# Two of five expert lanes run their experts from few tokens to many

### Which function is being tuned?

```python
_, idx = lax.top_k(jnp.where(expert_mask, sel, -jnp.inf), TOP_K)      # 8 of 64 per token
wts = jnp.take_along_axis(scores, idx, axis=-1)
wts = wts / (wts.sum(-1, keepdims=True) + 1e-20) * ROUTED_SCALE
...
def expert_block(args):
    tok, w, e = args
    xb = h_pad[tok]
    return swiglu(xb, w_gate[e], w_up[e], w_down[e]) * w[:, None]
...
return (routed + shared).reshape(b, n, d)
```

### Which lines change?

In lanes 1 and 3 an expert's first turn becomes the lane's length, less the expert's own blocks, less its old first turn; so the order within those lanes is the reverse. The lane's length, which was worked out later for `laneend`, is now worked out first.

```diff
+        length, turned_, swap = (cols[:, 9 + i:10 + i] for i in range(3))
...
+            link(dve.tensor_scalar(turned_, lane_, 1.0, None, ALU.is_equal))
+            link(dve.scalar_tensor_tensor(turned_, lane_, 3.0, turned_, ALU.is_equal, ALU.add))
             dve.wait_ge(sort_done, 2)
...
             link(dve.tensor_reduce(lane0, cuts, AX, ALU.max))
+            link(dve.tensor_tensor(above, above, below_sum, ALU.add))
+            link(dve.tensor_reduce(length, above, AX, ALU.min))
+            link(dve.tensor_tensor(length, length, total, ALU.min))
+            link(dve.tensor_tensor(length, length, lane0, ALU.subtract))
             link(dve.tensor_tensor(first_col, start_, lane0, ALU.subtract))
+            link(dve.tensor_tensor(swap, length, nf[:, NE:NE + 1], ALU.subtract))
+            link(dve.scalar_tensor_tensor(swap, first_col, -2.0, swap, ALU.mult, ALU.add))
+            link(dve.scalar_tensor_tensor(first_col, swap, turned_, first_col, ALU.mult, ALU.add))
...
             link(dve.tensor_tensor(end_col, first_col, nf[:, NE:NE + 1], ALU.add))
...
-            link(dve.tensor_tensor(above, above, below_sum, ALU.add))
-            link(dve.tensor_reduce(laneend, above, AX, ALU.min))
-            link(dve.tensor_tensor(laneend, laneend, total, ALU.min))
-            link(dve.tensor_tensor(laneend, laneend, lane0, ALU.subtract))
-            link(dve.tensor_tensor(laneend, laneend, end_col, ALU.is_gt))
+            link(dve.tensor_tensor(laneend, length, end_col, ALU.is_gt))
```

### Where does the old version spend its time?

How to read it: one execution, slowest core, us unless ns; L and a number is a source line. 1 busy time by engine, 2 the same in 40 slices (tenths; PEclk the granted TensorE clock), 3 DMA queues, 4 the chain that set the end, 5 groups by cost and what they waited for, 6 DMA issues and landing times.

```text
span 1180.0 us, 21472 instructions
## 1 busy us (share of the span) xinstructions
PE 1078.1 (91%) x6192; PEld 570.4 (48%) x6193; DVE 380.2 (32%) x966; ACT 270.8 (23%) x676; POOL 426.7 (36%) x476
## 2 busy tenths in 40 slices
PE   3799999989998998779999989999899989899865
PEld 3344444446776444445555544554455545455322
DVE  4211101017775133822322222232222222222365
ACT  3100010116776022011222211221122112122420
POOL 2011100003545031555555544555455545455200
PEclk9899999999999998979999989999999999999987
DMA  9931011054000501497998998999999999997295
GB/s 347 384 129 72 1 71 72 21 214 193 0 0 0 215 36 71 182 407 305 400 405 353 396 411 319 396 409 410 396 385 409 408 393 365 410 405 290 75 384 190
DMA packets 82605, 304.74 MB, mean 258 GB/s; under 512 B 16920, under 2 KB 17488, under 8 KB 65936
## 3 DMA queue, kind: packets, MB, share of 16 engines
q1 hardware_dynamic: 60272, 267.82, 57.8%
q0 software_dynamic: 17984, 33.63, 7.7%
q10 hardware_dynamic: 4320, 2.91, 0.9%
HBM read 293.76 MB, written 30.43 MB: 275 GB/s over the span
## 4 chain that ended last, share of the span: by engine, by line
PE 62%; DMA 14%; DVE 9%; issue 7%; SPq 6%; ACT 1%; POOL 0%; DVEq 0%; POOLq 0%; ACTq 0%
PE ps L1063 23%; PE ps L817 15%; PE ps L1092 11%; DMA hreg<-in_w_up 6%; PE ps L940 5%; DVE stat L1233 4%; DMA heap<-y_rows 3%; DMA heap<-in_w_mod 2%; SPq L459 2%; DMA heap<-in_w_up 2%; PE ps L765 2%; PE ps L1081 2%; SPq L463 1%; PE ps L846 1%; SPq L469 1%
## 5 line engine op out<-in xcount | busy, mean ns | idle before, releaser
L1063 PE MATMUL ps<-heap,sreg 128*64 128x256 f32 x2560 | 314.2, 389 | 17.5 <-DMA heap<-in_w_up 9.9
L1063 PEld LDWEIGHTS ps<-heap,sreg 128*64 128x64 f32 x2560 | 180.3, 139 | 147.8 <-issue 68.6
L1634 POOL DMA_INDIRECT hreg<-h_rows,take x168 | 170.3, 1014 | 59.2 <-issue 54.3
L1092 PE MATMUL ps<-heap,sreg 128*64 128x512 f32 x800 | 190.0, 596 | 0.5 <-ACT sreg L695 0.5
L817 PE MATMUL ps<-heap,hreg 128*128 128x512 f32 x416 | 183.9, 597 | 2.2 <-DVE hreg L1192 2.2
L1652 POOL DMA_INDIRECT y_rows<-freg,put x100 | 103.7, 1037 | 226.1 <-issue 219.4
L1463 DVE TENSOR_TENSOR sreg<-ps,heap 128x128 f32<-128x128 f32 x100 | 29.2, 292 | 421.7 <-ACT heap L708 421.7
L817 PEld LDWEIGHTS ps<-heap,hreg 128*128 128x128 f32 x416 | 77.9, 191 | 93.2 <-issue 91.9
L700 ACT ACTIVATE freg<-ps 128x512 f32<-128x512 f32 x100 | 59.7, 597 | 149.2 <-PE ps L1092 149.2
L1092 PEld LDWEIGHTS ps<-heap,sreg 128*64 128x64 f32 x800 | 57.6, 137 | 72.4 <-issue 58.1
L1454 DVE STREAM_TRANSPOSE sreg<-hreg 128x512 f32<-128x512 f32 x81 | 90.0, 1111 | 7.9 <-DMA hreg<-h_rows,take 7.1
(11 more groups left out here) (255 smaller groups left out, 964.6 us busy)
## 6 DMA issues: line engine op xcount, KB each, us to landing
heap<-in_w_down SPq DMA_DIRECT2D x63, 1024.0 KB, 14.6
heap<-in_w_gate SPq DMA_DIRECT2D x43, 1024.0 KB, 9.5
heap<-in_w_up SPq DMA_DIRECT2D x43, 1024.0 KB, 12.2
heap<-in_w_mod SPq DMA_DIRECT2D x12, 2048.0 KB, 12.3
hreg<-in_w_gate SPq DMA_DIRECT2D x20, 1024.0 KB
hreg<-in_w_up SPq DMA_DIRECT2D x20, 1024.0 KB
heap<-in_w_in SPq DMA_DIRECT2D x5, 2048.0 KB, 20.7
heap<-y_rows SPq DMA_DIRECT2D x5, 2048.0 KB, 11.2
```

The source lines that it names most:

```text
L1063: last = mm(pair(turnbuf(u))[64 * f:64 * f + 64], xgT[:, turnbuf(u), k], gu[:, :, k, P * f:P * f + P], start=(k == 0), stop=(k == KC - 1))
L1092: last = mm(ybank(turnbuf(u - 1))[64 * n:64 * n + 64], m[:, c], dn[:, c, n * 512:(n + 1) * 512], start=(c == 0), stop=(c == 1))
L1634: pool.indirect_dma_start(xg(u % U)[:, s * 256:s * 256 + 256], None, h2_dram.rearrange("r (q n) -> (r q) n", q=4), bass.IndirectOffsetOnAx ...
```

### How fast was the old version?

| | before |
|---|---|
| time, median of 3 runs (lowest to highest) | 1182.46 us (1181.05 to 1183.55) |
| the profiled execution: time / span | 1181.87 us / 1180.0 us |
| TensorE (PE) busy | 1078.1 us (91%) |
| VectorE (DVE) busy | 380.2 us (32%) |
| ScalarE (ACT) busy | 270.8 us (23%) |
| GpSimd (POOL) busy | 426.7 us (36%) |
| mean granted TensorE clock | 0.969 |
| read from HBM / written | 293.76 MB / 30.43 MB |

### What did the forecast say?

TensorE, nearly always busy, and DMA engines carrying about three loads per turn bound the loop. Stalls going from 30 to 31 to 35 us, plus 0.9 us of routing, were summed to about 3 us more: 1185 us, range 1177 to 1193.

### Did it help?

Run time went up by 0.96%.

| | before | after |
|---|---|---|
| time, median (lowest to highest), timed together | 1183.01 us (1181.05 to 1184.54) | 1194.94 us (1190.64 to 1197.16) |
| ratio after / before, 95% interval | | 1.0096 (1.0065 to 1.0126) |
| profiled execution: time / span | 1181.87 / 1180.0 us | 1190.64 / 1188.7 us |
| TensorE idle ahead of the gate and up matmuls (the page's costliest groups) | 28.2 us | 38.2 us |

The kernel became slower by about 1%, 12 us in the medians.

What follows compares the result with a forecast made beforehand.

Steps and rivals of the forecast that it cites:

- What bounds the loop: Expert loop: TensorE nearly always busy, DMA engines carry about three expert loads per turn, stalls follow turns where lanes coincide.
- Which loads move where: Weight queue: lane 1 reloads at turns 2, 4, 6, 8, 10, 13, 16; lane 3's loads stay; bytes the same.
- The longer routing chain, 0.9 us: Routing ahead of the loop: five more dependent small VectorE operations, one every 0.19 us, add 0.9 us.
- 1 to 5 us: Expert loop: stalls come to 31 to 35 us instead of 30 us, so 1 to 5 us more.
- Turn 17's stall of 5 us dissolves: Expert loop, turn 17: loads go from four to three, so its 5 us stall goes away.
- The new turns with four loads cost 1 to 2 us each: Expert loop: four new turns with four loads, each after a turn with only two, cost 1 to 2 us each.
- Turn 10 from 8 to 10 us, turn 14 unchanged: Expert loop: turn 10's stall grows from 8 to 10 us, turn 14's stays at 7 us.
- Turn 6 stays at 10 us: Expert loop, turn 6: the collision of loads stays, at 10 us.
- The way to the other side: Four-load turns start with an empty queue, so new stalls vanish and the dissolved one counts in full: near 1179 us.

Runs made afterwards that it cites:

- kernels with small loads: Orders of before and after, each down-weight load after turn 0 cut to 64 KB of its 1 MB: 1149.57 and 1149.98 us, against 1183.47 us of the kernel before.

### Why was the prediction wrong?

I predicted 1185 us (1177 to 1193), slower by about 3 us; measured was 1194.94 us, about 12 us slower. The side was right and the size was not: two terms of the sum failed, the stall of turn 17, which did not go, and the price of the new turns with four loads. A window is the time from one reload of lane 4 to the next; the one opened in turn n begins with its reload of that turn. The windows are read from one execution of each kernel.

**The main cause.** Turning lane 1 makes its reloads fall in the same turns as lane 2's. Turns with four or five expert loads then alternate with turns with two, where most turns had three. In the crowded turns the weights land late and TensorE waits (29.3 us in 13 waits instead of 20.6 us in 8); in the thin ones, and behind the stall followed in the trace (64 GB/s for 4 us), the DMA engines have too little to carry. With lane 1 alone turned the kernel took 1199.02 us against 1184.74 us of the kernel before, ratio 1.0115 (1.0066 to 1.0164); with lane 3 alone turned it took 1186.26 us, ratio 1.0013 (0.9995 to 1.0032). With both turned but lane 1 moved one turn later, so that all of its reloads but one leave lane 2's turns, it took 1187.45 us; with none turned but lane 1 moved, which makes fours and twos alternate too, it took 1191.31 us. And with most of the down weights left out, so that no load is late, the old and the new order took 1149.57 and 1149.98 us.

**Point by point.**

- *What bounds the loop* (about three expert loads per turn, stalls where lanes coincide): right. Free turns take 27.6 to 28.2 us, and the fullest windows move 409 to 412 GB/s.
- *Which loads move where* (loads per turn 2 4 2 4 2 5 2 4 2 5 2 3 3 4 2 4 3 3 2, lane 3's unmoved): right to the last turn in the weight queue's timeline of after.
- *The longer routing chain, 0.9 us*: right, 1.0 us by the trace. My sum took it in wrongly: 1 to 5 us and 0.9 us make about 4 us, not 3.
- *Turn 17's stall of 5 us dissolves*: this step failed, and it is the largest single term of the sum. Turn 17 has three loads now, not four. But turn 16 before it has four, and turn 17's loads came into a queue that was still full: lane 0's up weights, issued at 1003.1 us, landed 22.3 us later (the median of such loads in this kernel is 11.7 us), and the block that waited for them started at 1025.6 us. The two windows opened in turns 16 and 17 take 62.8 us, before the change they took 60.8. By my terms the two should have lost 3 to 4 us together (5 less for turn 17, 1 to 2 more for turn 16); they gained 2. I had counted loads per turn and left out what is carried over from the turn before.
- *The new turns with four loads cost 1 to 2 us each*: this step failed too, the price was too small. The windows opened in turns 2, 4 and 8 take 3.0, 5.9 and 1.7 us more than before, 10.6 us in place of 3 to 6. I had a four-load turn after a two-load turn start from a nearly empty queue, and reckoned that the last of its loads would be about in time. It was up to 3.8 us late, and a wait of that length also brought the clock down (granted 0.95 over that window). With lane 1 alone turned the same three windows cost 8.1, 3.2 and 3.9 us. It is not a fixed price either: with no lane turned and lane 1 a turn late, one window of four loads after a turn of two took 27.9 us, with no wait at all. What sets the size of each stall stays open.
- *Turn 10 from 8 to 10 us, turn 14 unchanged*: nearly right. The windows opened in turns 9 and 10 together take 1.2 us more, that of turn 14 0.8 us more.
- *Turn 6 stays at 10 us*: off the other way. With the turn before it, it takes 3.8 us less than before (63.3 against 67.1 us).
- *Turns of two loads*: left out of my sum. This is the same loss seen from the DMA engines, not a further term. After a stall in a crowded turn only one or two loads stand behind, while the stalled TensorE frees no buffer, and the queue runs dry: 64 GB/s for 4 us behind the stall of turn 4. Over the loop the time by which they fell short of 410 GB/s grew from 26.6 to 37.1 us.
- *The way to the other side* (the new stalls vanish and turn 17's counts in full, 1179 us): neither half happened in the changed kernel.

**What would have given the size.** The loop's 207.9 MB need 507 us at 410 GB/s, and with no load late the loop takes 501 us. So the DMA engines can't fall short of full flow without lengthening the loop, and the question to put to the change is for how long they will. The 507 us are only the bytes over the rate, so they don't answer it. It would take a count of the queue turn by turn, with what is left over from the turn before and TensorE's stalls fed back, as a stall delays the next requests. No run here tests such a count.

### What carries over to other kernels?

Where weights are reloaded into one buffer per lane and the DMA engines are as busy as TensorE, look at how many reloads fall into each stretch, and spread them; the total is no guide. Reordering work within a lane changes the phase of its reloads against the other lanes', and moving a lane by one turn can be worth more than its order: here it took the loss from 12 to 3 us. Before sizing such a change, compare the bytes at full flow (507 us here) with the loop when no load is late (501 us). Where the bytes take longer, time in which the DMA engines have too little asked of them is lost; where they don't, as in the kernels with small loads, it is free.

### What did the runs show of the hardware?

The gathers and scatters share the DMA engines with the weights, and the sum of all held at 409 to 412 GB/s in a full window of 28 us, with 418 in one of 4 us.

A stall costs TensorE more than its wait. After a wait of 3.84 us, which ended at 650.60 us, sixteen gate and up matmuls took 3.63 us instead of 1.95, close to half speed. The granted clock was 0.83 from 648 to 652 us and 0.74 from 652 to 656 us, so part of that time was at the lower level, 1.2 GHz, and the rest at 2.4. The length of the wait alone doesn't tell whether the clock falls, as these two rows from the timeline of after show:

```profile
590.74 1.95 PE L1064 MATMUL ps<-hreg,sreg 128*64 128x256 f32 x16 [2.37 <-DMA hreg<-in_w_up]
...
821.03 3.46 PE L1064 MATMUL ps<-heap,sreg 128*64 128x256 f32 x16 [2.28 <-DMA heap<-in_w_up]
```

The wait of 2.37 us left the clock alone, the one of 2.28 us did not. The Trainium skill, "TensorE: Matmul & The Clock Gate", section "What's actually happening", gives the clock the two states of 1.2 and 2.4 GHz and says that the moment of the switch varies with when the engine's work falls; 16 matmuls in 1.95 or in 3.63 us, nearly a factor of two, fit the first point, and these two rows fit the second.

The kernel after scattered over 6.5 us in four executions and the one with lane 1 alone turned over 9.9 us (1193.81 to 1203.67), and late loads are not all of that: the two kernels with small loads, in which nothing waits for weights, ranged over 7 us as well. Where that comes from stays open.
